# A two-layer hybrid block and a mixture-of-experts block on one core: the first weight piece behind each norm multiplied as plain fp32, and the first modulation closed by products with ones

## Chip, cores and metric

One core of a Trainium2 chip runs the whole computation in one launch. The metric is device microseconds of that core, the median of the runs shown. TensorE multiplies (PE, with its weight loads as PEld), VectorE is DVE, ScalarE is ACT, GpSimd is POOL; SyncE (SP) only issues loads.

## The reference, cut to what matters

Everything is fp32, 256 tokens by 1024 features.

```python
def first_block(x, c, ...):
    cond = jax.nn.silu(c)
    for l in range(DEPTH):                                   # DEPTH = 2
        mod = (cond @ w_ada[l] + b_ada[l])[:, None, :]       # 1024 x 6144
        sh_m, sc_m, g_m, sh_f, sc_f, g_f = jnp.split(mod, 6, axis=-1)
        h = _rmsnorm(x, norm_g[l, 0]) * (1.0 + sc_m) + sh_m
        y = _hybrid_mixer(h, ..., w_in[l], ..., w_out[l])    # three kinds of attention or scan
        x = x + g_m * _rmsnorm(y, norm_g[l, 1])
        h = _rmsnorm(x, norm_g[l, 2]) * (1.0 + sc_f) + sh_f
        y = jnp.square(jax.nn.relu(h @ w_up[l])) @ w_down[l] # 1024 x 4096 and back
        x = x + g_f * _rmsnorm(y, norm_g[l, 3])
    return x
# second block: z = x @ w_in_2 feeds three branches (rwkv, block attention, ssm), gates, out
# projection, layer norm, a routed mixture of 32 experts, and a last layer norm
```

## The kernel before, in words

**Pieces and the ring.** Weights stream from HBM in pieces of 1 MB (`SLOT`, 128 x 2048) through a ring of four buffers (`WeightRing`, lines 104 to 156). A piece is entered in the ring's order by `next`, SP loads the pieces in that order, and before it loads the piece four places on it waits until the piece that held the buffer is marked "used" (line 153). SP works strictly in order, so a piece marked late holds back all loads behind it.

**Split products.** Large products are not made from fp32 operands but from pairs. ACT copies an operand rounded into `hi` (fp32r; `Pairs.high`, L328 for weights), DVE subtracts it from the operand and leaves the rest in `lo` (`Pairs.low`, L338), and PE makes three products for each pair of tiles, hi by hi, hi by lo and lo by hi (`mm_split`, L262 to L264). The weights' buffer in the ring is "used" as soon as `low` is done. There are two pairs of buffers for the projections and the second block, three for the MLP. Some products are plain fp32: one matmul for each pair of tiles, straight from the ring (the gates at L2246, `product_cols` at L303, the out projection's first parts at L1775).

**Each norm's end.** Behind a norm the normalised rows are transposed by PE to feature columns (`turned_rows_tensor`, L706), DVE and ACT write them scaled and shifted to `hT` (`modulated_cols_vector`, L728, and `modulated_cols_scalar`, L743: DVE the tiles 0, 1, 4, 5, ACT the tiles 2, 3, 6, 7), then ACT makes the `hi` of the columns in four pieces (L749) and DVE the four `lo` (L734). The first weight piece is multiplied by `first_split_cols`, which waits for the `lo` of each two column tiles as it comes to them. This happens at five places: the mixer's projections of layers 0 and 1 (`projections_tensor`), the MLP's first up piece of layers 0 and 1 (`mlp_up_tensor`), and the second block's first piece (`units_tensor`, where x itself is turned to columns, L2158, L2180 and L2189). At each of them `high(0)` and `low(0)` stand by hand in the ACT and DVE programs: ahead of the columns in the mixers, between the norms of the first and the second half of the tokens in `out_end_scalar` and `out_end_vector` for the MLPs, and around the columns in `join_scalar` and `join_vector`.

**The order.** Each engine's program is a Python generator, and the order of its instructions is fixed when the kernel is built; `weave` mixes generators step by step. PE's fillers are `keep_going` (L270): products of the identity, whose result nobody reads. `mlp_tensor` makes up piece 0, up piece 1, down piece 0, up piece 2, down piece 1, and so on.

**The modulation.** DVE accumulates `cond @ w_ada` over eight loads (L593, L595) for each third `g`. The sum over the partitions closes a third. For g = 0 and 1 PE transposes 16 blocks into four takes of two banks (L538) and DVE reduces each bank (L608), adds the bias (L610) and makes the scale (L613). For g = 2 PE multiplies the 16 blocks by two columns of ones (L532) and DVE reads the result in one instruction (L602). The layer 0, g = 0 closing stands at the very start of the kernel, and the first columns wait for it.

## Time and profile before

| | |
|---|---|
| runs | 1658.87 us median of 3 (1657.02 to 1659.18) |
| profiled execution | 1663.86 us, its span 1662.6 us |
| busy | PE 1518.9 us (91%), DVE 1007.0 (61%), ACT 786.5 (47%) |
| mean granted clock of TensorE | 0.946 |
| loaded from HBM | 307.87 MB, 186 GB/s over the span |

The profiled execution is 5.0 us longer than the median, of which 1.3 us lie outside its span. A row of the timeline gives start, duration, engine, line, operation, operands and count; in brackets stands the idle time before it and what ended it. Rows of PE are passes: a plain fp32 product of 128 x 256 leaves two rows (the page counts 384 at L2246 for 192 products in the code), a transpose and an fp32r product one. Durations of PE rows overlap, so the price of one is the distance between starts.

### The profile page before, as it was taken

Reading aid. Unit: us, or ns where it says so; the run is one execution under the profiler, and the core shown is the slowest. Engines: PE = TensorE matmul, PEld = TensorE weight load, DVE = VectorE, ACT = ScalarE, POOL = GpSimd, SP = SyncE. Lnnn points to the kernel's source line nnn. Section 1 sums busy time; section 2 is a strip of 40 time slices with the busy share of each in tenths; the row PEclk is TensorE's granted clock in tenths of the full one; section 3 lists DMA queues with packets and bytes.
Section 4 is the critical chain, followed back from the end, with each engine's and each line's share of the span. In section 5 each row is a group of like instructions: output and inputs, shape, how many; then the busy total and the mean of one; then the engine's idle time right before and its main releaser. Section 6 shows DMA issues by size and latency. Waiting matters only on the chain.

```text
span 1662.6 us, 22787 instructions
## 1 busy us (share of the span) xinstructions
PE 1518.9 (91%) x9409; PEld 1292.9 (78%) x9409; DVE 1007.0 (61%) x1258; ACT 786.5 (47%) x1146; POOL 232.3 (14%) x337
## 2 busy tenths in 40 slices
PE   4988999999988999998998897889879899999997
PEld 4977889898987889997887786668768766666664
DVE  6567766566674664445365426875335666767676
ACT  3556464445556564554452312323201566666662
POOL 5322100000242000002781001210001000000000
PEclk9899999999999999999999897989859999999999
DMA  9865278776572165554432140202204389998982
GB/s 348 261 231 190 86 252 281 257 265 216 172 276 64 41 213 187 183 188 135 157 112 94 51 114 26 77 26 77 102 1 166 149 324 350 338 349 339 345 323 102
DMA packets 134589, 310.39 MB, mean 187 GB/s; under 512 B 6239, under 2 KB 99766, under 8 KB 114902
## 3 DMA queue, kind: packets, MB, share of 16 engines
q1 hardware_dynamic: 130326, 299.18, 50.8%
q0 software_dynamic: 3584, 8.71, 2.1%
q8 instruction: 74, 1.21, 0.3%
q10 hardware_dynamic: 576, 1.05, 0.2%
q14 instruction: 29, 0.24, 0.0%
HBM read 307.87 MB, written 1.05 MB: 186 GB/s over the span
## 4 chain that ended last, share of the span: by engine, by line
PE 74%; DVE 15%; ACT 6%; issue 2%; DMA 1%; POOL 1%; SPq 0%; DVEq 0%; ACTq 0%; POOLq 0%
PE bank L262 14%; PE bank L263 14%; PE bank L264 14%; PE bank L3758 7%; PE bank L303 4%; PE bank L2246 4%; PE bank L2547 2%; DVE ada L595 2%; PE bank L1128 2%; PE bank L1775 1%; PE bank L548 1%; PE bank L2672 1%; DMA weights<-in_w_up 1%; PE bank L3062 1%; DVE x L1154 1%
## 5 line engine op out<-in xcount | busy, mean ns | idle before, releaser
L338 DVE TENSOR_TENSOR mlp_weights_lo<-weights,mlp_weights_hi 128x2048 fp32r<-128x2048 f32 x64 | 146.5, 2291 | 62.2 <-ACT mlp_weights_hi L328 61.3
L262 PE MATMUL bank<-mlp_in_hi,mlp_weights_hi 128*128 128x256 f32 x512 | 145.1, 283 | 2.2 <-DVE mlp_in_lo L734 2.2
L328 ACT ACTIVATE mlp_weights_hi<-weights 128x2048 fp32r<-128x2048 f32 x64 | 121.9, 1908 | 49.8 <-issue 46.6
L264 PE MATMUL bank<-mlp_in_hi,mlp_weights_lo 128*128 128x256 f32 x512 | 144.9, 283 | 0.0
L263 PE MATMUL bank<-mlp_in_lo,mlp_weights_hi 128*128 128x256 f32 x512 | 144.9, 283 | 0.0
L3758 PE MATMUL bank<-weights,expert_hT 128*128 128x512 f32 x280 | 125.9, 592 | 0.5 <-ACT expert_hT L3808 0.5
L262 PE MATMUL bank<-expert_pair_hi,x_block_hi 128*128 128x512 f32 x280 | 113.2, 404 | 1.0 <-issue 1.0
L264 PE MATMUL bank<-expert_pair_hi,x_block_lo 128*128 128x512 f32 x280 | 109.7, 392 | 0.0
L263 PE MATMUL bank<-expert_pair_lo,x_block_hi 128*128 128x512 f32 x280 | 109.5, 391 | 0.0
L3722 DVE TENSOR_TENSOR expert_pair_lo<-expert_raw,expert_pair_hi 128x2048 fp32r<-128x2048 f32 x36 | 81.0, 2288 | 39.7 <-ACT expert_pair_hi L3713 39.7
L595 DVE SCALAR_TENSOR_TENSOR ada<-weights,cond,ada 128x2048 f32<-128x2048 f32 x42 | 100.1, 2384 | 2.1 <-DMA weights<-in_w_ada 1.5
L2246 PE MATMUL bank<-hT,weights 128*128 128x256 f32 x384 | 93.6, 399 | 8.1 <-ACT s_gates L2267 7.5
L262 PEld LDWEIGHTS bank<-mlp_in_hi,mlp_weights_hi 128*128 128x128 f32 x512 | 98.2, 192 | 3.6 <-issue 2.6
L262 PE MATMUL bank<-mlp_weights_hi,hidden_hi 128*128 128x512 f32 x256 | 100.0, 391 | 0.0
L263 PE MATMUL bank<-mlp_weights_lo,hidden_hi 128*128 128x512 f32 x256 | 100.0, 390 | 0.0
L264 PE MATMUL bank<-mlp_weights_hi,hidden_lo 128*128 128x512 f32 x256 | 99.6, 389 | 0.0
L263 PEld LDWEIGHTS bank<-mlp_in_lo,mlp_weights_hi 128*128 128x128 f32 x512 | 98.2, 192 | 1.1
L264 PEld LDWEIGHTS bank<-mlp_in_hi,mlp_weights_lo 128*128 128x128 f32 x512 | 98.2, 192 | 0.0
L3758 PEld LDWEIGHTS bank<-weights,expert_hT 128*128 128x128 f32 x280 | 52.9, 189 | 53.7 <-issue 50.3
L3722 DVE TENSOR_TENSOR expert_pair_lo<-weights,expert_pair_hi 128x2048 fp32r<-128x2048 f32 x34 | 76.4, 2289 | 28.2 <-ACT expert_pair_hi L3713 28.2
L2246 PEld LDWEIGHTS bank<-hT,weights 128*128 128x128 f32 x384 | 74.7, 200 | 23.6 <-issue 13.1
L3713 ACT ACTIVATE expert_pair_hi<-expert_raw 128x2048 fp32r<-128x2048 f32 x36 | 66.9, 1908 | 35.0 <-DMA expert_raw<-in_expert_w_gate 33.0
(750 smaller groups left out, 3790.1 us busy)
## 6 DMA issues: line engine op xcount, KB each, us to landing
weights<-in_w_ada SPq DMA_DIRECT2D x48, 1024.0 KB, 5.1
weights<-in_w_in SPq DMA_DIRECT2D x45, 1024.0 KB, 5.3
weights<-in_expert_w_down SPq DMA_DIRECT2D x35, 1024.0 KB, 6.7
weights<-in_w_up SPq DMA_DIRECT2D x32, 1024.0 KB, 5.6
weights<-in_w_down SPq DMA_DIRECT2D x32, 1024.0 KB, 5.2
expert_raw<-in_expert_w_gate SPq DMA_DIRECT2D x18, 1024.0 KB, 4.9
expert_raw<-in_expert_w_up SPq DMA_DIRECT2D x18, 1024.0 KB, 6.2
weights<-in_expert_w_gate SPq DMA_DIRECT2D x17, 1024.0 KB, 4.9
```

Of the source, the lines that this page charges most:

```text
L262: pe.e.matmul(out, lhsT[0], rhs[0], start=start, stop=False)
L263: pe.e.matmul(out, lhsT[0], rhs[1], start=False, stop=False)
L264: return pe.e.matmul(out, lhsT[1], rhs[0], start=False, stop=stop)
L303: ins = pe.e.matmul(bank[:, j * SEQ:(j + 1) * SEQ], w[:, k, j * P:(j + 1) * P], xT[:, k, :], start=k == 0, stop=k == tiles - 1)
L328: act.e.activation(self.of(n)[0], ring.view(name), ACT.Copy).then_inc(*act.mark(*self.key, "high", n))
L338: dve.e.tensor_tensor(lo, ring.view(name), hi.bitcast(F32), SUB).then_inc(*dve.mark(*self.key, "low", n))
L595: dve.e.scalar_tensor_tensor(part, ring.view(name), s.cond[:, k:k + 1], part, MULT, ADD).then_inc(*dve.mark(*name))
L1128: ins = pe.e.matmul(bank[:, n % 2 * 256:n % 2 * 256 + 256], inT[:, k, t * P:(t + 1) * P], w[:, k, :], start=k == 0, stop=k == KT - 1)
L2246: ins = pe.e.matmul(bank[:, j * SEQ:(j + 1) * SEQ], w[:, k, j * P:(j + 1) * P], c.hT[:, k, :], start=k == 0, stop=k == KT - 1)
L3713: act.e.activation(pair[0][:, :, i * D_EXPERT:(i + 1) * D_EXPERT], expert_raw(s, kind, n), ACT.Copy).then_inc(*act.mark("expert", "high", ...
L3722: dve.e.tensor_tensor(pair[1][:, :, part], expert_raw(s, kind, n), pair[0][:, :, part].bitcast(F32), SUB).then_inc(*dve.mark("expert", "lo ...
L3758: ins = pe.e.matmul(outs[2 * (n % 2) + half], s.e_hT[n % 2][:, k * P:(k + 1) * P], raw[:, k, half * 512:(half + 1) * 512], start=k == 0, s ...
```

## The change

The first piece at each of the five places is no longer split. `Pairs.plain(0)` only enters it in the ring; its `high` and `low` are gone (five of each). PE multiplies it by the unsplit columns `hT` in plain fp32 (`first_product_cols`: 16 products of 128 x 256 in place of 48 fp32r ones), waiting for the columns of each two tiles and no longer for their `lo`. The piece is marked used by that product. The `hi` and `lo` of the columns are still made, and PE waits for all four `lo` before piece 1. Some waits of PE ahead of the first piece and a filler of 15 products in front of the first mixer go. The closing of layer 0, g = 0 is made as that of g = 2: 16 products with ones into one bank, one addition.

```diff
+def first_product_cols(pe, bank, xT, w, *cols):
+
+    for j in range(2):
+        for k in range(KT):
+            if j == 0 and k % 2 == 0:
+                yield from pe.wait_ge(*cols, k)
+            ins = pe.e.matmul(bank[:, j * SEQ:(j + 1) * SEQ], w[:, k, j * P:(j + 1) * P], xT[:, k, :], start=k == 0,
+                              stop=k == KT - 1)
+    return ins
...
 class Pairs:
     def high(self, n):
-        if n >= len(self.pairs):
+        if n >= len(self.pairs) and n - len(self.pairs) not in self.whole:
...
+    def plain(self, n):
+
+        self.c.ring.next((*self.key, n), self.pieces[n])
+        self.whole.add(n)
...
 def modulation_tensor(c, s, l):
-        if g == 2:
-            bank = yield from c.diff_banks.take(pe, "ada columns", l, g)
+        if g == 2 or (l, g) == (0, 0):
+            bank = yield from (c.diff_banks if g else c.ada_banks).take(pe, "ada columns", l, g)
             for n in range(16):
                 ins = pe.e.matmul(bank[:, 2 * n:2 * n + 2], part[:, n * P:(n + 1) * P], c.ones[:, 0:2], start=True, stop=True)
...
 def projections_tensor(c, s, l):
     for n, (kind, _, width) in enumerate(projection_units(s)):
-        yield from pe.wait_ge("in", l, "low", n)
+        if n in pairs.whole:
+            yield from c.ring.wait_ge(pe, ("in", l, n))
+        else:
+            yield from pe.wait_ge("in", l, "low", n)
+            if n == 1:
+                for k in range(0, KT, 2):
+                    yield from pe.wait_ge("mixer in", l, "low", k)
         bank = yield from c.proj_banks.take(pe, "in", l, n)
-        if n == 0:
-            ins = yield from first_split_cols(pe, bank, s.h_pair, pairs.of(n), "mixer in", l, "low")
+        if n in pairs.whole:
+            ins = yield from first_product_cols(pe, bank, s.hT, c.ring.view(("in", l, n)), "mixer in", l, "cols")
...
+        if n in pairs.whole:
+            pe.also("used", "in", l, n)
...
 def out_end_vector(c, s, l):
         if t == 0:
-            yield from s.mlp_weights.low(0)
+            s.mlp_weights.plain(0)
 def out_end_scalar(c, s, l):
-        if t == 0:
-            yield from s.mlp_weights.high(0)
...
 def first_block_tensor(c):
     yield from some_steps(ada, KT)
-    keep_going(c, c.rows.pe, c.banks[4], 15)
...
-        for k in (4, 6):
-            yield from c.mlp.pe.wait_ge("read", "mlp in", l, k)
-        yield from c.mlp.pe.wait_ge("read", "mlp in", l, 0)
-        yield from c.mlp.pe.wait_ge("read", "mlp in", l, 2)
 def first_block_vector(c):
-        yield from s.in_weights.low(0)
+        s.in_weights.plain(0)
 def first_block_scalar(c):
-        yield from s.in_weights.high(0)
```

`mlp_up_tensor` and `units_tensor` are changed as `projections_tensor` is, `join_scalar` and `join_vector` lose their `high(0)` and `low(0)`, and `modulation_vector` reads the one bank by L602 for layer 0, g = 0.

## Rows read from the trace of the kernel before

**Rows 1.** The page: the chain that ended last, share of the span by engine.
```profile
PE 74%; DVE 15%; ACT 6%; issue 2%; DMA 1%; POOL 1%; SPq 0%; DVEq 0%; ACTq 0%; POOLq 0%
```
**Rows 2.** The chain in order of time (start, us, what): 16 plain products of 128 x 256.
```profile
968.11 6.91 PE bank L303 x32
```
**Rows 3.** PE's timeline: first and last of the 48 passes of one split piece.
```profile
241.43 0.28 PE L262 MATMUL bank<-mlp_in_hi,mlp_weights_hi 128*128 128x256 f32 x1
...
247.06 0.28 PE L264 MATMUL bank<-mlp_in_hi,mlp_weights_lo 128*128 128x256 f32 x1
```
**Rows 4.** The timeline of the start: closing, columns, first and second piece.
```profile
31.32 3.87 PE L538 MATMUL bank<-identity,ada 128*128 128x128 f32 x16 [4.57 <-DVE ada L595]
...
36.16 0.17 DVE L613 SCALAR_TENSOR_TENSOR in_scale_m<-mod,vec 128x8 f32<-128x8 f32 x1
...
38.45 1.89 DVE L728 TENSOR_SCALAR hT<-bank,in_scale_m,mod 128x256 f32<-128x256 f32 x4
...
41.09 0.36 PE L262 MATMUL bank<-mixer_in_hi,mixer_weights_hi 128*128 128x256 f32 x1 [2.29 <-DVE mixer_in_lo L734]
...
43.57 2.29 DVE L338 TENSOR_TENSOR mixer_weights_lo<-weights,mixer_weights_hi 128x2048 fp32r<-128x2048 f32 x1 [0.82 <-ACT mixer_weights_hi L328]
```
**Rows 5.** Stretches: us, busy time of PE, PEld, DVE, ACT, POOL; granted clock; DMA share; GB/s.
```profile
31.00:34.50 3.50, 3.18 (x14) 2.71 (x15) 1.77 (x4) 1.91 (x1) 0.00 (x0) 0.50 1.10 348
...
42.40:45.70 3.30, 3.30 (x18) 3.30 (x18) 2.48 (x2) 1.07 (x1) 1.41 (x3) 0.51 1.06 166
...
64.00:69.50 5.50, 5.50 (x27) 5.50 (x27) 1.61 (x1) 3.29 (x7) 3.67 (x6) 0.50 1.02 357
```
**Rows 6.** PE's timeline: products with two columns of ones, layer 0 and layer 1.
```profile
179.68 2.27 PE L532 MATMUL bank<-ones,ada 128*128 128x2 f32 x10
...
551.84 2.60 PE L532 MATMUL bank<-ones,ada 128*128 128x2 f32 x22
```
**Rows 7.** Stretches within those of layer 0, columns as in rows 5.
```profile
178.00:179.00 1.00, 1.00 (x11) 1.00 (x11) 0.23 (x2) 1.00 (x1) 0.00 (x0) 0.99 0.00 0
179.00:180.00 1.00, 1.00 (x7) 1.00 (x6) 0.55 (x2) 0.90 (x6) 0.00 (x0) 0.50 0.00 0
```
**Rows 8.** The timeline at the MLP of layer 0: filler, first piece, the fourth piece's high and low.
```profile
220.49 3.31 PE L270 MATMUL bank<-identity 128*128 128x128 f32 x16
224.27 0.35 PE L262 MATMUL bank<-mlp_in_hi,mlp_weights_hi 128*128 128x256 f32 x1 [0.46 <-DVE mlp_in_lo L734]
...
235.16 1.90 ACT L328 ACTIVATE mlp_weights_hi<-weights 128x2048 fp32r<-128x2048 f32 x1
```
**Rows 9.** SP's loads there, and a load's way in the chain and in the page.
```profile
213.86 0.37 SPq L154 DMA_DIRECT2D weights<-in_w_up  x1
...
199.18 10.31 DMA weights<-in_w_up
...
weights<-in_w_up SPq DMA_DIRECT2D x32, 1024.0 KB, 5.6
```
**Rows 10.** The timeline at the mixer of layer 1.
```profile
415.90 3.80 PE L270 MATMUL bank<-identity 128*128 128x128 f32 x24
421.21 0.35 PE L262 MATMUL bank<-mixer_in_hi,mixer_weights_hi 128*128 128x256 f32 x1 [1.51 <-DVE mixer_in_lo L734]
...
423.69 2.29 DVE L338 TENSOR_TENSOR mixer_weights_lo<-weights,mixer_weights_hi 128x2048 fp32r<-128x2048 f32 x1 [0.83 <-ACT mixer_weights_hi L328]
```
**Rows 11.** The timeline at the MLP of layer 1.
```profile
591.97 1.95 PE L270 MATMUL bank<-identity 128*128 128x128 f32 x16
595.70 0.36 PE L262 MATMUL bank<-mlp_in_hi,mlp_weights_hi 128*128 128x256 f32 x1 [1.78 <-DVE mlp_in_lo L734]
...
598.29 4.49 DVE L338 TENSOR_TENSOR mlp_weights_lo<-weights,mlp_weights_hi 128x2048 fp32r<-128x2048 f32 x2 [0.93 <-ACT mlp_weights_hi L328]
```
**Rows 12.** The chain and PE's timeline at the second block's first piece.
```profile
784.80 0.35 PE L262 MATMUL bank<-x_in_hi,input_weights_hi 128*128 128x256 f32 x1 [2.14 <-ACT x_in_hi L2180]
...
788.38 3.50 DMA rw_g<-in_rwkv_g
```

More of the change, by code:

```diff
@@ L270, in keep_going @@
         pe.e.matmul(bank[:, 0:P], c.identity, c.identity, start=True, stop=True)
-def first_split_cols(pe, bank, xT, w, *low):
-    for j in range(2):
-        for k in range(KT):
-            if j == 0 and k % 2 == 0:
-                yield from pe.wait_ge(*low, k)
-            ins = mm_split(pe, bank[:, j * SEQ:(j + 1) * SEQ], [v[:, k, j * P:(j + 1) * P] for v in w],
-                           [v[:, k, :] for v in xT], k == 0, k == KT - 1)
-    return ins
 def split_cols(pe, bank, xT, w):
@@ L335, in low @@
         yield from dve.wait_ge(*self.key, "high", n)
-        if n >= len(self.pairs):
+        if n >= len(self.pairs) and n - len(self.pairs) not in self.whole:
             yield from dve.wait_ge(*self.key, "product", n - len(self.pairs))
@@ L591, in modulation_vector @@
                 if g == 2:
-                    yield from dve.wait_ge("ada columns", l, 0, 3)
+                    yield from dve.wait_ge("mod", l, 0)
                 dve.e.tensor_scalar(part, ring.view(name), s.cond[:, 0:1], None, MULT).then_inc(*dve.mark(*name))
@@ L1274, in mlp_up_tensor @@
     pe = c.mlp.pe
-    yield from pe.wait_ge("mlp", l, "low", up_piece(n))
+    if n:
+        yield from pe.wait_ge("mlp", l, "low", up_piece(n))
+    else:
+        yield from c.ring.wait_ge(pe, ("mlp", l, 0))
+    if n == 1:
+        for k in range(0, KT, 2):
+            yield from pe.wait_ge("mlp in", l, "low", k)
     bank = yield from c.up_banks.take(pe, "up", l, n)
-    w = s.mlp_weights.of(up_piece(n))
-    ins = split_cols(pe, bank, s.mlp_pair, w) if n else (yield from first_split_cols(pe, bank, s.mlp_pair, w, "mlp in", l, "low"))
+    if n:
+        ins = split_cols(pe, bank, s.mlp_pair, s.mlp_weights.of(up_piece(n)))
+    else:
+        ins = yield from first_product_cols(pe, bank, s.hT, c.ring.view(("mlp", l, 0)), "mlp in", l, "cols")
     ins.then_inc(*pe.mark("mlp", l, "product", up_piece(n)))
+    if n == 0:
+        pe.also("used", "mlp", l, 0)
     yield STEP
@@ L2165, in input_units @@
             *((ROWS, s.mb_v[:, :, 256 * n:256 * n + 256]) for n in range(2))]
-def join_tensor(c, s):
-    pe = c.join.pe
-    for k0 in range(0, KT, 2):
-        yield from pe.wait_ge("read", "x cols", k0)
 def join_scalar(c, s):
     act = c.join.act
-    yield from s.input_weights.high(0)
     yield from x_cols_evacuate(c, act, s, ("x cols",), (2, 6), c.turn_banks)
@@ L2185, in join_vector @@
     yield from x_cols_evacuate(c, dve, s, ("x cols",), (0, 4), c.turn_banks)
-    yield from s.input_weights.low(0)
+    s.input_weights.plain(0)
     for k0 in range(0, KT, 2):
@@ L2195, in units_tensor @@
     for n, (kind, _) in enumerate(input_units(s)):
-        yield from pe.wait_ge("in 2", "low", n)
+        if n:
+            yield from pe.wait_ge("in 2", "low", n)
+        else:
+            yield from c.ring.wait_ge(pe, ("in 2", n))
+        if n == 1:
+            for k in range(0, KT, 2):
+                yield from pe.wait_ge("x low", k)
         bank = yield from c.side_banks.take(pe, "in 2", n)
         if n == 0:
-            ins = yield from first_split_cols(pe, bank, s.x_pair, s.input_weights.of(n), "x low")
+            ins = yield from first_product_cols(pe, bank, c.hT, c.ring.view(("in 2", 0)), "read", "x cols")
         else:
@@ L2203, in units_tensor @@
         if n == 0:
+            pe.also("used", "in 2", 0)
             yield from pe.wait_ge("landed", "vectors 2")
```

9 lines of the change are left out of this document (5 added, 4 removed).

## The prediction

> **What bounds the kernel now.** I read the page first: TensorE carries 74% of the chain that ended last [rows 1], so the question at each of the five places is when PE starts its second piece, because from there on PE runs nearly without a break. Then I read the timeline of all engines around each place, to see what the first piece waits for; then PE's granted clock in short stretches, because a plain piece is longer and the change alters what PE does just before it; last SP's loads, because a piece that is used later frees its buffer later.
>
> **The price of a piece.** A split piece is 48 passes whose starts lie 5.63 us apart from first to last, 5.63 / 47 = 0.12 us each, 5.76 us in all [rows 3]. Sixteen plain products take 6.91 us, 0.432 us each [rows 2]. So at full clock each of the five first pieces costs PE 1.15 us more. The change pays only where the piece starts earlier by more than that. At half clock the trace has no plain product of this shape; an upper bound is twice the full price, 0.864 us, a lower one the full price itself. I take the upper one, since fp32r passes go from 0.12 to 0.21 us there (27 passes in 5.5 us [rows 5]).
>
> **Place 1, the mixer of layer 0, closing.** Now the closing begins at 31.32, the scale is made at 36.16 to 36.33, and the first piece starts at 41.09 [rows 4]. The 16 transposes and the four reductions go. In their place come 16 products with ones, 32 passes. Their price is in the trace: 22 passes in 2.60 us in layer 1, less some 0.15 us in which the last one drains, 0.111 us each, at full clock; 10 in 2.27 us in layer 0, less the same drain, 0.213 us each, at half [rows 6]. Which one holds? At 31 to 34.5 us the granted clock is 0.50, the 1.2 GHz level [rows 5]. In layer 0 the clock fell from 0.99 to 0.50 while PE ran such products and nothing else, its busy time 1.00 of each microsecond before and after [rows 7]. What goes with a fall will hardly bring a rise, so I take it that the closing stays at half clock: 32 x 0.213 = 6.8 us, end at 38.15. Reading the drain (0.2), one addition, one scale (0.2 each) gives 38.75, against 36.33 now: 2.4 us later. The lower bound is full clock throughout, 32 x 0.111 = 3.6 us, ready at 35.5.
>
> The Trainium skill (TensorE: Matmul & The Clock Gate, Part 1) says that the warm-up is a budget of time and not of a number of matmuls. By it these products would bring the clock back as any others do, which is rival B's case; the trace so far speaks against it.
>
> **Place 1, first piece.** The columns: DVE needs 1.89 us for its four tiles and starts now at 38.45, behind `low(0)` [rows 4]. That is 2.29 us gone, but the scale comes at 38.75, so the columns start 0.3 us later than now. The first two are ready at 39.7. PE starts at 39.75, 1.3 us earlier than now, since it no longer waits for `hi` and `lo`. Its clock is then low. How long? Under dense work the trace shows 3.3 us (42.4 to 45.7) and 5.5 us (64 to 69.5) at half [rows 5]; I take 4.5. In these it makes 5.2 products, the other 10.8 take 4.7 us: end at 48.9. Now the piece lost 3.3 us / 2 to the low clock as well [rows 5] and ended at 41.09 + 5.76 + 1.65 = 48.5. The second piece can't start before its own `lo`, now 43.57 + 2.29 = 45.86 [rows 4]; it moves with the scale and the columns, by 0.3 to 1.3 us, to 47.2 at most. That doesn't decide. **Place 1: +0.4 us**, bounds -2.6 (second piece at 45.9, behind its `lo`, if all runs at full clock) and +0.9 (5.5 us at half).
>
> **Place 2, the MLP of layer 0.** `high(0)` and `low(0)` stood between the two halves of the norm, but the second half waits for PE's last out product in any case; of their going I expect 0.4 us, an estimate by the little that DVE has to do between that product and the second half. Then PE has a filler of 16 passes, 3.31 us at half clock, from 220.49 to 223.8, and the first piece starts at 224.27 [rows 8]. The filler stays. 0.4 us earlier it ends at 223.4 less 0.2 of drain, and the piece starts at 223.2, when the columns (made in 1.9 us behind the transposes) are there. 223.2 + 6.9 = 230.1, against 224.27 + 5.76 = 230.0 and a transposition in between: **-0.1 us**. If the filler runs at full clock, 1.95 us as at place 4 [rows 11], the piece starts at 221.5 and its `low(1)` decides, at 228.8: bound -1.5.
>
> **Place 3, the mixer of layer 1.** Without `low(0)` in front (2.3 us) DVE's columns start with the transposes, near 415; PE's filler now decides, to 419.7 less drain, 419.55 [rows 10]. End at 426.45, against 421.21 + 5.76 = 426.97. `low(1)` ends now at 425.98 and moves with the columns to 423.7 [rows 10]. **-0.5 us**, bounds -1.5 (a filler of 24 passes at full clock, 0.12 each, ends 1 us earlier) and 0.
>
> **Place 4, the MLP of layer 1.** The norm is decided by PE and ACT, nothing there. The filler ends at 593.92 less drain, the piece starts at 593.75 in place of 595.70 and ends at 600.65 in place of 601.46 [rows 11]. `low(1)`, the first half of 4.49 us from 598.29, ends at 600.5 [rows 11], so no more than this is to be had: **-0.8 us**.
>
> **Place 5, the second block.** The piece starts when the filler ends, 782.5 in place of 784.80, and ends at 789.4 in place of 790.56. But PE's next instruction transposes small vectors which POOL's queue delivers at 788.38 + 3.50 = 791.9 [rows 12]. POOL starts these loads when the block before is over, which doesn't move. So the gain here is 0. A cost may appear: PE now idles 2.5 us in place of 1.3. After 2.29 us idle the clock fell for 3.3 us (41.09, then 42.4 to 45.7) [rows 4, 5]; after 2.14 us (784.80) I find no fall [rows 12]. A fall costs 3.3 / 2 = 1.7 us of dense PE work; between 0 and 1.7 I take half, **+0.8 us**.
>
> **What hides and what is held back.** The five `high` (1.9 us) and `low` (2.3 us) that go were on ACT and DVE; only what is said above of them was in anyone's way. The buffer of piece 0 is now free after the product. SP's next load moves from 38.5 to 48.9 at place 1, at place 2 from 213.86 [rows 9] to 230.2, by 8 us at place 3, 15 at place 4 and 5 at place 5, and all loads behind it queue. The tightest is the MLP of layer 0: ACT takes that piece at 235.16 [rows 8]. A load lands 5.6 us after issue [rows 9], so at 235.8, 0.6 late. Then 1.9 for `high`, 2.3 for `low`: 240.1, and PE wants it at 241.43 [rows 3]. It is covered with 1.3 us to spare; if the load took longer than 6.9 us, PE would wait.
>
> **Sum.** +0.4 - 0.1 - 0.5 - 0.8 + 0.8 = -0.2 us, made against the profiled 1663.86 us. That execution lies 5.0 us above the median, 1658.87; the shift carries over: 1658.7. A measurement of this kernel can tell about 0.2%, 3.3 us, from no change.
>
> **Rival A, held buffer (slower).** The load at 199.18 took 10.31 us [rows 9]. If the one issued at 230.2 does so as well, three loads having queued up with it, it lands at 240.5; `high` and `low` end at 244.9 and PE stands 3.5 us in front of up piece 2. It decides from a landing of 6.9 us. For it: SP's queue gets three loads at once. Against it: at 199 POOL's broadcasts ran beside, at 230 nothing does, and the DMAs lie idle before. With the rest: 1658.7 + 3.5 = 1662.2; with place 5's whole clock fall 1663.0. Chance 0.14.
>
> **Rival B, the closing warms PE (faster).** If the products with ones raise the clock within some 4.5 us as dense work did, the closing ends near 37, PE's first piece starts at 38.5 at full clock and ends at 45.4, and the second starts behind its `lo` at 45.9: -2.6 in place of +0.4. With fillers at full clock, places 2 and 3 give another 1 to 2 us. Total -3.2 to -5.5: 1654.5. Against it stand [rows 6, 7]. This is what the page of the clock gate cited above would have. Chance 0.20.
>
> **Rival C, PE-bound after all.** The pieces start no earlier because something I took for covered (banks, the fillers at half clock) holds them, and each place pays 1.15 us: +1.15 x 4 at places 1 to 4, 1663. It could be so only where PE already waits less than 1.15 us, as at place 2 (0.46 us idle [rows 8]). Chance 0.06.
>
> **How the numbers follow.** The forecast's case has 0.60, its own range is the bounds of the places, -2.5 to +2.5 us. The range reaches to most of B and to A: 1654.0 to 1662.7. Faster by over 3.3 us, below 1655.6: B and the lower corner of the rest, 0.22. Slower, above 1662.2: A, C and the upper corner, 0.16. Within: 0.62.
>
> **What would show it.** Right: in the profile after, 32 passes of L532 from 31.3 to about 38 at granted clock 0.5; the first plain piece from 39.7 to 48.9; first pieces starting near 419.5, 593.7 and 782.5 (shifted by what went before); the vectors' transposition still at the end of POOL's loads; ACT's take of the fourth piece a little later at the MLP of layer 0 without an idle PE. Wrong: an idle PE in front of up piece 2 (A), the closing over before 37 (B), or a second mixer piece that starts over 1 us away from where it does now.

## The result, and the profile after

The changed kernel takes 1651.64 us (median of 7 runs, 1650.18 to 1653.3), against 1660.39 us for the kernel before in the same session (7 runs): a ratio of 0.9948, 95% interval 0.9932 to 0.9965. In a later session it was 0.9971 (0.9957 to 0.9985). Over everything measured, 21 runs of the changed kernel have a mean of 1652.9 us and 138 of the kernel before one of 1659.3 us: **6.4 us faster**. I had forecast 0.2 us less, which is no change, and the measured time lies below my range (1654.0 to 1662.7). In what follows all times of a kernel are means, since its single runs spread widely (the kernel before: 1651.2 to 1668.0, standard deviation 3.1).

The profiled execution after took 1652.09 us (span 1650.8, granted clock 0.948). Its chain, beside [rows 1], has a little more PE in it:
```profile
PE 76%; DVE 14%; ACT 6%; issue 2%; DMA 1%; POOL 1%; SPq 0%; DVEq 0%; ACTq 0%; POOLq 0%
```

**Place 1.** The timeline of the start, which answers to [rows 4]:
```profile
31.11 6.99 PE L537 MATMUL bank<-ones,ada 128*128 128x2 f32 x32 [5.58 <-DVE ada L600]
...
38.34 0.17 DVE L618 SCALAR_TENSOR_TENSOR in_scale_m<-mod,vec 128x8 f32<-128x8 f32 x1
...
39.69 9.05 PE L295 MATMUL bank<-hT,weights 128*128 128x256 f32 x32 [1.59 <-DVE hT L733]
48.38 0.47 PE L262 MATMUL bank<-mixer_in_hi,mixer_weights_hi 128*128 128x256 f32 x1
```
And the stretch in which the products with ones end (columns as in [rows 5]):
```profile
36.00:37.00 1.00, 1.00 (x6) 1.00 (x6) 0.00 (x0) 0.00 (x0) 0.00 (x0) 0.50 1.05 394
37.00:38.00 1.00, 1.00 (x6) 1.00 (x5) 0.00 (x0) 0.00 (x0) 0.00 (x0) 0.50 1.08 440
```
To be seen: the closing ran at 1.2 GHz to its end, at 38.10, though PE was busy all the time; the scale was ready at 38.51, and the first plain piece took from 39.69 to 48.74. The forecast had 38.15, 38.75, and 39.75 to 48.9. ACT reads the finished first piece at 48.77, in the profile before at 48.60: nothing gained and 0.2 us lost between these two executions.

**Place 2.** PE's timeline at the MLP of layer 0, beside [rows 8]; below it SP's first load behind the held buffer and ACT's take of the fourth piece:
```profile
213.89 1.95 PE L270 MATMUL bank<-identity 128*128 128x128 f32 x16
215.68 7.07 PE L295 MATMUL bank<-hT,weights 128*128 128x256 f32 x32
...
222.62 0.36 PE L262 MATMUL bank<-mlp_in_hi,mlp_weights_hi 128*128 128x256 f32 x1
```
```profile
222.78 0.37 SPq L154 DMA_DIRECT2D weights<-in_w_up  x1
...
228.20 1.92 ACT L328 ACTIVATE mlp_weights_hi<-weights 128x2048 fp32r<-128x2048 f32 x1 [0.44 <-DMA weights<-in_w_up]
```
The filler takes 1.95 us here, not the 3.31 us of [rows 8]: it ran at 2.4 GHz. The held load did come late (ACT waits 0.44 us for it, 5.4 us behind its issue), and PE did not notice; its windows over that time:
```profile
228.00:233.00 5.00, 5.00 (x26) 4.21 (x25) 2.78 (x2) 4.74 (x5) 0.00 (x0) 1.00 1.02 408
233.00:238.00 5.00, 5.00 (x40) 4.83 (x39) 4.29 (x3) 1.41 (x2) 0.00 (x0) 1.00 1.09 381
```
**Places 3, 4 and 5**, beside [rows 10 to 12]:
```profile
408.52 4.59 PE L270 MATMUL bank<-identity 128*128 128x128 f32 x24
412.95 7.07 PE L295 MATMUL bank<-hT,weights 128*128 128x256 f32 x32
419.67 0.47 PE L262 MATMUL bank<-mixer_in_hi,mixer_weights_hi 128*128 128x256 f32 x1
...
584.99 1.95 PE L270 MATMUL bank<-identity 128*128 128x128 f32 x16
586.78 7.07 PE L295 MATMUL bank<-hT,weights 128*128 128x256 f32 x32
593.66 0.39 PE L262 MATMUL bank<-mlp_in_hi,mlp_weights_hi 128*128 128x256 f32 x1
...
775.68 7.07 PE L295 MATMUL bank<-hT,weights 128*128 128x256 f32 x32
783.52 0.32 PE L2223 MATMUL bank<-identity,vector_rows 110*128 110x110 f32 x1 [0.77 <-DMA rw_g<-in_rwkv_g]
```
At all of them the plain piece follows the filler without a gap. At place 5 PE waits 0.77 us for the vectors, and no fall of the clock follows.

Against this, one difference lies where nothing was changed. From ACT's reading of the first mixer piece of layer 0 to its reading of `z`, the first profile of the kernel before takes 64.7 us and this one 60.4, with the same instructions. So the experiments had two questions: what each place is worth, and what such a stretch has to do with it.

### The profile page after: what moved, and what is told of

Same layout as the page of the kernel before. It is cut to its first block, busy times and chain, and to the rows that moved or that the text cites. A ratio compares the mean times of both kernels' runs of the same rounds, so it can differ in the third digit from the quotient of the medians.

```text
span 1650.8 us, 22578 instructions
## 1 busy us (share of the span) xinstructions
PE 1516.8 (92%) x9315; PEld 1287.5 (78%) x9315; DVE 993.7 (60%) x1249; ACT 777.9 (47%) x1141; POOL 238.3 (14%) x337
## 4 chain that ended last, share of the span: by engine, by line
PE 76%; DVE 14%; ACT 6%; issue 2%; DMA 1%; POOL 1%; SPq 0%; DVEq 0%; ACTq 0%; POOLq 0%
PE bank L262 14%; PE bank L263 14%; PE bank L264 14%; PE bank L3775 7%; PE bank L303 4%; PE bank L2263 4%; PE bank L2564 2%; DVE ada L600 2%; PE bank L295 2%; PE bank L1143 2%; PE bank L1798 2%; DMA weights<-in_w_ada 1%; PE bank L537 1%; PE bank L553 1%; PE bank L2689 1%
## 5 line engine op out<-in xcount | busy, mean ns | idle before, releaser
L343 DVE TENSOR_TENSOR mlp_weights_lo<-weights,mlp_weights_hi 128x2048 fp32r<-128x2048 f32 x62 | 141.9, 2291 | 58.9 <-ACT mlp_weights_hi L328 56.8
L328 ACT ACTIVATE mlp_weights_hi<-weights 128x2048 fp32r<-128x2048 f32 x62 | 118.1, 1908 | 53.3 <-issue 42.7
L262 PE MATMUL bank<-mlp_in_hi,mlp_weights_hi 128*128 128x256 f32 x480 | 136.0, 283 | 0.0
L264 PE MATMUL bank<-mlp_in_hi,mlp_weights_lo 128*128 128x256 f32 x480 | 135.9, 283 | 0.0
L263 PE MATMUL bank<-mlp_in_lo,mlp_weights_hi 128*128 128x256 f32 x480 | 135.8, 283 | 0.0
L262 PEld LDWEIGHTS bank<-mlp_in_hi,mlp_weights_hi 128*128 128x128 f32 x480 | 92.0, 192 | 1.3 <-DVE mlp_weights_lo L343 0.2
L263 PEld LDWEIGHTS bank<-mlp_in_lo,mlp_weights_hi 128*128 128x128 f32 x480 | 92.0, 192 | 1.1
L264 PEld LDWEIGHTS bank<-mlp_in_hi,mlp_weights_lo 128*128 128x128 f32 x480 | 92.0, 192 | 0.0
```

What stands on the lines that cost most here:

```text
L262: pe.e.matmul(out, lhsT[0], rhs[0], start=start, stop=False)
L263: pe.e.matmul(out, lhsT[0], rhs[1], start=False, stop=False)
L264: return pe.e.matmul(out, lhsT[1], rhs[0], start=False, stop=stop)
L328: act.e.activation(self.of(n)[0], ring.view(name), ACT.Copy).then_inc(*act.mark(*self.key, "high", n))
L343: dve.e.tensor_tensor(lo, ring.view(name), hi.bitcast(F32), SUB).then_inc(*dve.mark(*self.key, "low", n))
```

## The experiments

Eighteen labels follow. Fourteen were timed (12 executions each; old_closing and after_fill 6), four were run once for their trace; again_before, again_after and the four labels with "look" are the two kernels themselves. The table has the mean, its difference to the 1659.3 us of the kernel before, the ratio in its own session and the mean granted clock.

| run | what it is | us | diff | ratio (95%) | clock |
|---|---|---|---|---|---|
| again_before | before, again | 1659.5 | +0.2 | 0.9999 (0.9982-1.0016) | 0.950 |
| ones_only | closing alone (filler of 15 gone) | 1660.6 | +1.3 | 1.0008 (0.9990-1.0026) | 0.947 |
| only_mlp | places 2 and 4 alone | 1653.6 | -5.7 | 0.9964 (0.9947-0.9980) | 0.951 |
| again_after | changed, again | 1653.6 | -5.7 | 0.9971 (0.9957-0.9985) | 0.951 |
| no_mlp | changed less 2 and 4 | 1657.2 | -2.1 | 0.9984 (0.9967-1.0001) | 0.949 |
| no_mix | changed less 1 and 3 | 1658.8 | -0.5 | 0.9996 (0.9982-1.0009) | 0.948 |
| no_s2 | changed less 5 | 1656.0 | -3.3 | 0.9978 (0.9966-0.9991) | 0.950 |
| old_closing | changed, closing as before | 1654.0 | -5.3 | 0.9959 (0.9942-0.9975) | 0.950 |
| late | changed, pieces start late | 1657.9 | -1.4 | 0.9993 (0.9978-1.0007) | 0.949 |
| late_fill | late, gaps filled | 1660.6 | +1.3 | 1.0001 (0.9989-1.0014) | 0.951 |
| before_held | before, buffers held | 1658.4 | -0.9 | 0.9994 (0.9977-1.0010) | 0.950 |
| before_fill | before, gaps filled | 1654.4 | -4.9 | 0.9975 (0.9964-0.9986) | 0.951 |
| before_nofill | before, fillers gone | 1664.1 | +4.8 | 1.0033 (1.0017-1.0049) | 0.942 |
| after_fill | changed, gaps filled | 1653.7 | -5.6 | 0.9961 (0.9946-0.9976) | 0.952 |

**The parts, one by one.** Each is the diff with pieces of it undone. old_closing changes the condition in the tensor and the vector half of the modulation back and has the filler of 15 again; no_mix, no_mlp and no_s2 split their first pieces again, with `high(0)` and `low(0)` of the weights back in their old places (shown for the mixer); ones_only has all five split:
```diff
--- old_closing
-        if g == 2 or (l, g) == (0, 0):
+        if g == 2:
--- no_mix
+        elif n == 0:
+            ins = yield from first_split_cols(pe, bank, s.h_pair, pairs.of(n), "mixer in", l, "low")
...
-        s.in_weights.plain(0)
+        yield from s.in_weights.low(0)
```


> The kernel before once more, with a trace of its own. Luck theory: the stretches at half clock in layer 0 (42 to 46, 63 to 69, 80 to 83, 104 to 111, 131 to 135, 141 to 145, 179 to 186 us) and in the second block (807 to 811, and the 7.5 us piece at 824) stand elsewhere, and the second piece of the MLP of layer 0 starts anywhere from 224 to 231 us. Fixed theory (the clock's falls are tied to the kernel's start and to where PE idles): they stand within 0.5 us of where they stood, and that piece starts at 230 +- 0.7. Time within 0.2% of before in either.

> The closing by products with ones and the filler of 15 gone, all five first pieces split as before. By the predicted working the scale is 2.2 us later (38.3 in place of 36.2 to 36.3), the first piece starts about 43.3 at half clock: slower by 2 to 4 us (1.001 to 1.0025). If the closing is what brings the 8.7 us (by moving all that follows against the clock), faster by 4 us or more.

> The changed kernel with the first pieces of both MLPs split again. By places: the gain at the MLPs, 1.6 + 0.8 us in the traces, is given back: 2.4 us slower than the changed kernel, 0.996 of before. If the split first pieces were what held the clock down behind them, more is given back, 5 us: 0.998.

> The changed kernel with the first pieces of both mixers split again (closing by ones stays, filler of 15 stays out). By places: place 1 loses what plain gave it there, the second piece starts at 50 to 51 in place of 48.4, place 3 about 0: 2 to 3 us slower than the changed kernel, 0.9965 of before. If plain first pieces in the mixer of layer 0 are what brings the 5.9 us between 48 and 193 us, it is 5 to 6 us slower than the changed kernel, 0.998.

> The changed kernel with the second block's first piece split again (places 1 to 4 stay changed). The forecast by which place 5 costs 0.8 us expects it 0.8 us faster than the changed kernel. The landmarks of the profiles of the first session say otherwise: from the transposes to the second unit the split version takes 21.6 to 24.2 us and the plain one 21.0 to 21.3, and behind it the split one has a half-clock stretch each time and the plain one none: 1.3 to 3.3 us slower than the changed kernel. What the first session left over (the five parts tried there do not add up to the whole) would need 3.8 us here.

> The changed kernel with the first closing of the modulation by 16 transposes, four reductions and the filler of 15 passes, as before; the five plain pieces stay. The scale comes 2.2 us earlier than behind the products with ones (36.2 against 38.4), the columns and the first piece start earlier by as much; the second piece then waits for its lo at about 45.9 or, after the first piece at half clock, starts at 47 to 47.5 in place of 48.4. I expect it 1 to 2 us faster than the changed kernel, as the run called ones_only was 1.1 us slower than the kernel before in its session: 1651 to 1652. If the products with ones are worth their place because they leave ACT and DVE free or warm PE, it is slower: 1654 or more.

> The changed kernel itself again, so that it is timed in the same session as the three that follow and gives a second profile. Both theories expect 1651 to 1653 us. In the profile the places should stand as in the first one against PE's own landmarks, but with the half-clock stretches elsewhere: if the gain of 8 us were a stroke of luck in the clock, this mean would come out 3 us or more above the 1651.7 of the first seven runs.

again_before takes the same time as before, and in its profile the half-clock stretches of layer 0 don't stand where they stood: they begin at 61.1, 78.2 and 102.0 us in place of 62.9, 80.0 and 103.9, the one at 42.4 is missing, and the second piece of the MLP starts at 227.65 and not at 230. So "fixed" is refuted; nor are they scattered at random, since three of them moved together by 1.8 to 1.9 us. The closing by ones alone costs 1.3 us, if anything (2 to 4 had been expected, and in its profile PE stands idle 5.2 us ahead of the first piece, where the filler is gone); giving it up inside the changed kernel brings nothing either (1654.0 against 1652.9, where 1 to 2 us less had been expected). The profile of old_closing has the second piece at 45.70 in place of 48.38, 2.7 us earlier, but the time doesn't follow: a first hint that a few us at the start are not kept. Each place is worth something when it is taken out of the changed kernel: the mixers 5.9 us (1658.8 - 1652.9), the MLPs 4.3, the second block 3.1. With the closing's +1.3 that would be 12.0 us in all, and the whole gains 6.4. **The parts don't add up**: the 5.6 us between are more than the spread of the runs allows (3.3 us, 95%). For the mixers and the MLPs the results lie nearer the second number of the expectations (5 to 6, and 5), by which a place is worth more than what is seen at the place; for the second block 3.1 us lies at the upper end of what its traces gave, and against the forecast, which had it 0.8 us the other way.

**Where the time lies in the traces.** I read each profile by landmarks that both kernels have: place 1 from the start to ACT's reading of the first mixer piece (`xbc`), places 2 and 4 from the first split product of the out projection to ACT's reading of the first up piece, place 3 from the first transposition of the norm's rows to `xbc`, place 5 from the first transposition of `x` to ACT's reading of the second unit. To have more than two of each kernel, four were run for the trace alone.

> The kernel before, for one more trace. If the stretches behind the places belong to the kernel, the one behind the second mixer piece of layer 0 takes 64.7 us again and the one behind the second unit of the second block 31.6 us or more. If they are draws of the single execution, at least one of the two new traces shows them at 60 to 62 and at 30.1 to 30.5 us.

> As the look before it: the kernel before once more. The five places against PE's landmarks should stay within 1 us of their mean so far (start to second piece 47.8, then 31.5, 16.6, 30.7 and 22.4 us) if their accounting carries the explanation.

> The changed kernel, for one more trace. If the stretches behind the places belong to the kernel, they take 60.4 and 30.1 us again; if they are draws, one of the two new traces shows 62 us or more in the first. The five places should take 49.2, 29.75, 16.2, 29.75 and 21.1 us, within 0.5 us each.

> As the look before it: the changed kernel once more. Both at once at 60.4 and 30.1 us, while both looks at the kernel before show 64.7 and 31.6 or more, would make it four traces against four and the stretches a part of the gain.

The four traces of each kernel (profile before or after, again, look 1, look 2), in us:

| stretch | before | after | mean diff | forecast |
|---|---|---|---|---|
| place 1 | 48.60, 47.00, 47.11, 48.29 | 48.77, 49.09, 48.64, 47.87 | +0.8 | +0.4 |
| place 2 | 31.37, 30.73, 31.15, 30.88 | 29.75, 29.75, 29.76, 29.76 | -1.3 | -0.1 |
| place 3 | 15.89, 17.38, 17.38, 17.37 | 16.23, 16.23, 16.18, 16.16 | -0.8 | -0.5 |
| place 4 | 30.60, 30.63, 30.62, 30.62 | 29.75, 29.76, 29.76, 29.76 | -0.9 | -0.8 |
| place 5 | 21.57, 24.24, 23.77, 22.12 | 20.95, 21.14, 21.08, 22.90 | -1.4 | +0.8 |
| `xbc` to `z`, layer 0 | 64.74, 64.64, 57.56, 62.13 | 60.44, 60.47, 60.34, 61.78 | -1.5 | 0 |
| `z` to out, layer 0 | 85.58, 85.45, 87.12, 87.11 | 83.83, 83.88, 83.79, 85.62 | -2.0 | 0 |
| second to sixth unit | 33.47, 31.63, 30.14, 30.52 | 30.14, 30.14, 30.13, 30.14 | -1.3 | 0 |

Everything else agrees within 0.2 us on the mean, if the mixer of layer 1 is taken as one stretch. Cut at `z` as in layer 0, its first half is 1.4 us shorter after the change (63.0 to 63.2 us before, 61.7 after, in each of the four) and its second 1.3 us longer (80.7, 80.8, 80.8 and 82.4 before, 82.4 four times after): here the stretches at half clock do stand elsewhere after the change, in all four traces, and the time stays the same. So the places give 3.5 us, and 4.8 us lie in three stretches with the same instructions (these eight executions differ by 8.3 us, somewhat more than the means). The first of these four shows what such a stretch is. ACT's readings in the trace of look_before_1:
```profile
47.11 0.60 ACT L848 ACTIVATE xbc<-bank 128x512 f32<-128x512 f32 x1 [3.63 <-PE bank L264]
...
104.67 0.60 ACT L850 ACTIVATE z<-bank 128x512 f32<-128x512 f32 x1 [0.73 <-PE bank L264]
```
and in that of again_before, the same kernel:
```profile
47.00 0.60 ACT L848 ACTIVATE xbc<-bank 128x512 f32<-128x512 f32 x1 [3.65 <-PE bank L264]
...
111.64 0.60 ACT L850 ACTIVATE z<-bank 128x512 f32<-128x512 f32 x1 [3.32 <-PE bank L264]
```
One kernel, both executions at 47 us, and 7 us apart 60 us later. In look_before_1 the clock stays at 2.4 GHz throughout; in again_before it stands at 1.2 GHz three times in between (from 61, 78 and 102 us). As the expectation of look_before_1 had it, this makes the length of the stretch a draw of the single execution; whether the change alters the odds of the draw is left open by it. The second stretch is such a draw too: over twenty traces of all kernels it takes one of three values, 83.8 to 83.9, 85.4 to 85.6 or 87.1, and each of them occurs behind plain and behind split pieces.

**Is it the idle PE?** What decides whether the clock falls could still be the change's doing: ahead of four of its five split pieces the profiled execution before leaves PE idle for 1.5 to 2.3 us [rows 4, 10 to 12] (over its four traces 0.8 to 3.2 us). Two kernels alter these gaps and nothing else in the program. The first is this one, the second (before_nofill) has none of the four fillers:
```diff
--- before_fill
-    keep_going(c, c.rows.pe, c.banks[4], 15)
+    keep_going(c, c.rows.pe, c.banks[4], 25)
-            keep_going(c, c.rows.pe, c.banks[7], 12)
+            keep_going(c, c.rows.pe, c.banks[7], 22)
-        keep_going(c, c.out.pe, c.banks[6], 8)
+        keep_going(c, c.out.pe, c.banks[6], 18 if l else 8)
-    keep_going(c, c.rows.pe, c.banks[7], 10)
+    keep_going(c, c.rows.pe, c.banks[7], 20)
```


> The kernel before with ten passes more (1.2 us at full clock, 2.1 at half) in the fillers ahead of four of its first pieces (both mixers, the MLP of layer 1, the second block), where PE stands idle 1.5 to 2.3 us: nothing else moves. If an idle gap of that length costs half-clock stretches behind it, this is 2 to 4 us faster than the kernel before. If the clock has nothing to do with the gain, it is the same, or up to 1 us slower where a filler at half clock ends behind the data.

> The kernel before without the fillers that stand directly ahead of its first pieces (15 passes at place 1, 12, 8 and 10 at the others), so that PE's gap there grows by 1 to 3 us; nothing else moves, and no data comes later. If the idle gap ahead of a first piece costs clock, this is 2 to 6 us slower than the kernel before (1659.1 us): 1661 to 1665. If the clock has nothing to do with these gaps, it is the same, or 0 to 1.5 us faster where a filler at half clock ended behind the data.

(A product of `keep_going` is two passes in the profile. The counts in these expectations and in those of late_fill, after_fill and old_closing are products; the passes are twice as many, and their times too.)

With nothing but longer fillers the kernel before is 4.9 us faster; without them it is 4.8 us slower, at a clock of 0.942 in place of 0.950. The windows of before_fill at place 1, filler and then piece:
```profile
34.90:41.40 6.50, 6.50 (x51) 6.50 (x51) 6.27 (x12) 3.99 (x8) 4.89 (x8) 0.83 1.01 343
41.50:46.00 4.50, 4.50 (x40) 4.50 (x39) 3.42 (x3) 1.84 (x2) 2.22 (x5) 1.00 1.08 212
```
and those of the kernel before, gap and then piece:
```profile
38.50:41.00 2.50, 0.30 (x3) 0.11 (x1) 2.50 (x7) 1.53 (x3) 2.50 (x5) 1.00 0.88 242
41.00:46.80 5.80, 5.71 (x35) 5.74 (x36) 4.04 (x4) 2.47 (x3) 2.81 (x6) 0.71 1.05 201
```
The piece starts 0.3 us later behind the filler, and is through 1.1 us earlier, because it runs at 2.4 GHz. (That fall is no rule either: in two of the four traces of the kernel before it is missing, and the piece is through at 47.0 and 47.1, earlier than the 47.46 of before_fill.) In before_nofill the first up piece of layer 0, behind its gap (first its first pass, then the windows of the gap and of the piece):
```profile
218.88 0.55 PE L262 MATMUL bank<-mlp_in_hi,mlp_weights_hi 128*128 128x256 f32 x1 [3.57 <-DVE mlp_in_lo L734]
```
```profile
215.00:218.80 3.80, 0.30 (x2) 0.00 (x0) 2.66 (x6) 3.25 (x7) 0.00 (x0) 0.50 0.06 22
218.80:224.80 6.00, 5.92 (x39) 5.95 (x39) 5.08 (x5) 4.37 (x4) 0.00 (x0) 0.75 0.01 3
```
PE starts it at 1.2 GHz and spends half of the piece's time there. So the length of these gaps together is worth 5 us each way, nearly as much as the change. The mean clock tells only part of it: without the fillers it falls by 0.007, with the longer ones it rises by 0.0015, for the same 5 us.

**Start or gap?** The changed kernel removes both the late start and the gap. The next pair tries to tell them apart:
```diff
--- late (and "mlp in", l, "low" and "x low" in the other two callers)
-            ins = yield from first_product_cols(pe, bank, s.hT, c.ring.view(("in", l, n)), "mixer in", l, "cols")
+            ins = yield from first_product_cols(pe, bank, s.hT, c.ring.view(("in", l, n)), "mixer in", l, "low")
--- late_fill, against late (and 12, 8 and 10 become 18)
+    keep_going(c, c.rows.pe, c.banks[4], 14)
--- after_fill, against the changed kernel (and 8, 8 and 5 between the halves of the transposes)
+    keep_going(c, c.rows.pe, c.banks[4], 7)
```


> The changed kernel, but each plain first piece waits for the low halves of its columns in place of the columns, as the split piece did: all work on the weights stays away, only PE's early start is taken back, by 1.2 to 1.5 us a place, and the idle gap ahead of the piece is back. If the gain is schedule alone (starts that come earlier), this loses 1.2 to 1.5 us at places 1 to 4 and nothing at place 5, where PE waits for the vectors: 5 to 6 us in all, 1657 us. If the idle gaps also bring half-clock stretches, 2 to 4 us more: 1659 to 1661. If the gain came from ACT and DVE, which no longer split the first piece, it stays at 1652.

> The kernel of the run called late (plain first pieces that start only behind the low halves of their columns, mean 1657.9 us) with its idle gaps of 1.8 to 3.8 us ahead of the pieces filled by passes (14 at place 1, 6 to 10 more at the others). The pieces start where they did there. If what late lost against the changed kernel (4.3 us in the same session) is the start alone, this is 1657 to 1658 us; if it is the clock behind the idle gap, it is 1653 to 1655.

> The changed kernel with passes in PE's gaps that are left at the five places: 7 between the closing and the first piece at place 1 (1.59 us idle there), 8 more between the two halves of the transposes at places 2 to 4 (1.7 us idle), 5 at place 5 (1.04 us idle). None of them should hold the data up by more than 0.3 us. If an idle PE there costs half-clock stretches behind it, this is 1 to 4 us faster than the changed kernel (1652.9 us, the mean of its 19 runs): 1649 to 1652. If only starts count, it is the same within 1 us or up to 0.5 us slower.

Late start with its gap costs 5.0 us against the changed kernel (1657.9 - 1652.9); 1657 had been expected if the start alone counts, 1659 to 1661 if the clock falls too. At place 4 its profile shows the start and the gap: the plain piece waits for the low halves and the next one starts at 595.51.
```profile
588.72 7.14 PE L295 MATMUL bank<-hT,weights 128*128 128x256 f32 x32 [1.79 <-DVE mlp_in_lo L739]
595.51 0.47 PE L262 MATMUL bank<-mlp_in_hi,mlp_weights_hi 128*128 128x256 f32 x1
```
No fall follows: the clock stands at 1.00 from 588.7 to 596.0, as it does at place 2, and both places take 2.0 us more than in the changed kernel (31.77 and 31.75 against 29.75). There the start alone costs 2.0 us. The two filled kernels don't answer the question for the rest, since I overfilled them. In late_fill the filler at place 1 ends after the data, and the piece starts at 42.88 in place of 41.39; in after_fill, at 41.16 in place of 39.69:
```profile
31.19 6.98 PE L537 MATMUL bank<-ones,ada 128*128 128x2 f32 x32 [5.84 <-DVE ada L600]
38.04 3.33 PE L270 MATMUL bank<-identity 128*128 128x128 f32 x14
41.16 8.02 PE L295 MATMUL bank<-hT,weights 128*128 128x256 f32 x32
```
A filler at 1.2 GHz lasts twice as long as it was sized for. Both came out against their expectations: after_fill no faster than the changed kernel (1649 to 1652 expected), late_fill 2.7 us slower than late (neither 1657 to 1658 nor 1653 to 1655). How the 5 us of late divide between start and clock over its twelve runs stays open; the one trace is on the side of the start.

**The held buffer, and the MLPs alone.** Two questions were left: whether the vectors at place 5 land sooner because SP's ring load no longer runs beside them, and whether the MLP pair is worth 2 us, as in its traces, or 4, as by no_mlp.
```diff
--- before_held, against the kernel before
-        dve.also("used", *name)
+        if n or self.key[0] not in ("in", "mlp", "in 2"):
+            dve.also("used", *name)
...
+        if n == 0:
+            pe.also("used", "in", l, 0)
```
(The last two lines stand for the mixers; the MLPs and the second block have theirs.) only_mlp is the kernel before with the change's two MLP places.


> The kernel before with one thing alone of the change: the ring buffer of each first piece comes free behind its product on PE and no longer behind the subtraction on DVE, so SP's next load is issued later at all five places, the split pieces stay. By rival A of the forecast (the held buffer makes up piece 2 late) this is 1 to 3.5 us slower than the kernel before. If the late ring load is what lets the vectors' loads at place 5 land sooner, the last of them lands 2.9 to 3.3 us after its issue in the profile, in place of 3.5 to 4.7, and the time is 0 to 1.5 us shorter: 1657.7 to 1659.2 against the mean of 1659.2. If the buffer has nothing to do with either, the landing stays at 3.5 us or more and the time the same.

> The kernel before with the two MLP places alone changed (plain first up pieces; mixers, closing and second block as before). The traces give these places 1.3 and 0.9 us: 1657.0 by the mean. Taking them out of the changed kernel cost 4.3 us, by which it would be 1654.9. The forecast's own -0.1 and -0.8 give 1658.3.

The held buffer alone costs nothing (-0.9 us, within what the spread allows). Its profile has SP's ring load issued 2.4 us behind the last of the vectors' loads, and that last vector load still takes 3.7 us to land (POOL's issue, and PE's transposition 3.73 us behind it):
```profile
787.87 0.60 POOL L84 DMA_DIRECT2D rw_g<-in_rwkv_g  x1
...
791.60 0.32 PE L2213 MATMUL bank<-identity,vector_rows 110*128 110x110 f32 x1 [1.35 <-DMA rw_g<-in_rwkv_g]
```
So in this trace the ring load is not the cause, and my guess falls. The two MLP places alone give 5.7 us (3.6 to 7.8 by the spread), nearly all that the change gives and more than the 2.2 us of the traces, and only_mlp's own trace has 29.74 at places 2 and 4, as in the changed kernel. The rest of what they bring is outside them. No version tried is faster than the changed kernel by its mean; the shortest single run of all, 1646.6, belongs to only_mlp.

## Why the prediction was wrong

**The price of a piece held.** The plain piece takes 7.07 us with its drain, the split one 6.0 from start to reading: 1.1 us, as [rows 2, 3] gave.

**Place 1 held**, against the execution that it was worked out from. The products with ones never brought the clock back, as I read out of [rows 6, 7]: in three of the four traces they ran at 0.50 from first to last, in the fourth the clock fell from full 0.7 us after their start. Passes of the plain piece start 0.43 us apart at 1.2 GHz, two for each product, which is the upper price that I took. ACT's reading came at 48.59 on the mean, where the forecast's +0.4 on 48.60 gives 49.0. That the place loses 0.8 us over four traces, and not 0.4, comes from the kernel before, which has no fall behind its gap in two of the four (47.00 and 47.11). Rival B's mechanism is refuted: the closing didn't warm PE. What the Trainium skill says there (TensorE: Matmul & The Clock Gate, Part 1: the warm-up is a budget of time and not of a number of matmuls) doesn't hold for these products; the row 31.11 to 38.10, PE busy throughout at 0.50, decides.

**Place 4 held**, -0.9 against -0.8: the kernel before idles 1.78 us there in all four traces without a fall behind it, so this is the earlier start alone.

**Place 3 came out near by luck**: -0.8 on the mean, by my step -0.5. "PE's filler now decides, to 419.7 less drain, 419.55" is 8.2 us behind the first transposition. In the changed kernel the piece starts 9.1 us behind it, because the filler takes 4.59 us, mostly at 1.2 GHz; against the profiled 15.89 us the place is 0.3 us longer. The gain comes from the other three traces of the kernel before (17.4 us). There the filler runs at 2.4 GHz, PE idles 3.15 us, and the clock falls in the split piece, as in again_before:
```profile
412.74 2.84 PE L270 MATMUL bank<-identity 128*128 128x128 f32 x24
418.74 0.36 PE L262 MATMUL bank<-mixer_in_hi,mixer_weights_hi 128*128 128x256 f32 x1 [3.15 <-DVE mixer_in_lo L734]
```
```profile
418.70:424.70 6.00, 5.96 (x37) 5.99 (x38) 3.99 (x4) 2.41 (x3) 0.00 (x0) 0.72 0.67 213
```

**Place 2 failed**: "PE has a filler of 16 passes, 3.31 us at half clock". I took that half clock, seen in one execution, for a property of the place. In all four traces of the changed kernel the filler runs in 1.95 us, and in two of the four of the kernel before. What I had as the bound, -1.5 us, was near the truth, -1.3. Even where the filler before was at full clock, the gain is 1.0 us, because then the split piece waited 1.8 us for its low halves. (The sum itself had a slip: 230.1 against 230.0 with a transposition only on the old side; that transposition stands in the changed kernel too, at 222.59.)

**Place 5 failed**: "after 2.29 us idle the clock fell [...] between 0 and 1.7 I take half, +0.8 us". I charged the changed kernel with a fall for its new gap and the kernel before with none, since its one trace had none there. Two of the four traces of before lose by one (24.24 and 23.77 us), behind the wait for the vectors. Of the four after, one is the forecast's case, 2.19 us idle and then a fall (22.90). In the other three the clock falls earlier, in the transposes and the filler (2.9 us in place of 2.4); the piece starts later, PE idles 0.8 to 1.0 us in place of the forecast's 2.5, and no fall follows. That POOL's loads don't move held (the last is issued 11.9 us behind the first transposition in both kernels), but over four traces each the last of them landed after 2.9 to 3.3 us in place of 3.5 to 4.7, so that the vectors were there 1.0 us sooner. Why is open.

**Rival A failed.** The load came late as worked out (5.4 us behind its issue, ACT waits 0.44), PE ran at 5.00 of 5.00 through it, and before_held shows no cost. **Rival C failed** too: at all five places the plain piece starts as soon as the filler ends or the columns are there.

**The step that failed most** is the sum itself: "+0.4 - 0.1 - 0.5 - 0.8 + 0.8 = -0.2 us", five local terms, each from the clock of one execution, added to a program that otherwise keeps its time. The four traces of each kernel give -3.5 us for the five places; by that, 2.9 of the measured 6.4 us lie outside them, a term that I had put at nothing. These are stretches whose length depends on where the clock falls; fillers alone move the whole by +4.8 and -4.9 us. The trace before did show that the clock could matter: four gaps of 1.5 to 2.3 us, a fall behind one of them that I priced at 1.7 us, and half-clock stretches in the same layer later on. Half a chance of such a fall for each of the four gaps removed would have made the forecast 4 x 0.5 x 1.7 = 3.4 us faster. (That is hindsight, and somewhat high: in the four traces of before a fall stands right behind 5 of the 16 gaps ahead of a split piece, 2 at place 1 and 3 at place 3.)

**The range was too narrow by its own working.** The bounds of the places were -2.6, -1.5, -1.5, -0.8 and 0; they add up to -6.4 us, and not to the -2.5 that the forecast gave as "the bounds of the places". That the measured gain is 6.4 us too is chance: places 1 and 3 never came to their bounds.

Rival B's 1654.5 lay nearest to the measured time, with a wrong mechanism.

What isn't settled: why the stretches behind the places come out shorter for the changed kernel. Less time at the low clock is at most a small part of it: over the runs the mean granted clock is 0.9505 after and 0.9497 before (163 and 167 us at 1.2 GHz), in the four traces each 167 and 168 us. The rest would have to be what PE does in the half-clock stretches, and no run isolates that. Four traces against four, with values of the kernel before on both sides of those after in the first stretch, can't tell a systematic part from draws; that the MLP places alone give 5.7 us, with 2.2 of them in the places, that taking out a place costs more than the place shows, and that the half-clock stretches did move in layer 1, argues for a systematic one, but it wasn't shown.

## What to carry to other kernels

One profile shows one draw of the clock. Before pricing a place by it, take the row's time at either level, ask which one another execution would see, and carry both; a half-clock filler or a gap without a fall is not a property of the place. Where PE stands idle a few us ahead of dense work, try a filler first: here it gave three quarters (4.9 of 6.4 us) of what the rewritten code gave, with four numbers changed. And size it in the time that it takes at 1.2 GHz (14 passes: 3.33 us, against 1.73 us at full clock), or it ends behind the data.

## What the hardware showed that I had not expected

- The same kernel, at the same point of its run within 0.1 us, took 57.6 or 64.6 us for the next stretch, by three half-clock stretches or none. The Trainium skill (TensorE: Matmul & The Clock Gate, Part 1) says that the watch on activity runs freely and that a kernel's cold matmuls differ from run to run; these two traces agree. Here the spread of the whole run, 1651.2 to 1668.0 us, is larger than what the change gave. Time and mean granted clock go together over the runs of the kernel before (correlation -0.76 over 131 of them; 0.955 in the shortest, 0.941 in the longest).
- Such differences don't carry on to the end one for one. old_closing is 2.7 us ahead at the second piece and no faster at the end; the four executions of the changed kernel begin layer 1's norm up to 2.5 us apart and yet have their half-clock stretches at the same instructions from there to the end of the layer (16.16 to 16.23 us at place 3, 144.1 behind it).
- The last of POOL's vector loads lands 2.9 to 3.3 us after its issue in the ten traces with a plain piece at place 5, and 3.1 to 4.7 in the ten with a split one. SP's ring load is not what tells them apart: it comes 1.2 to 3.0 us behind that issue in all the plain ones, but in before_held, split, too (2.4 us behind, landing after 3.7). What does is open.
